# First tap and final product of the prompt convolution groups on GpSimd, the keys' scale in the recurrence

**Trace summary.** How to read it: one execution, slowest core, us unless ns; L and a number is a source line. 1 busy time by engine, 2 the same in 40 slices (tenths; PEclk the granted TensorE clock), 3 DMA queues, 4 the chain that set the end, 5 groups by cost and what they waited for, 6 DMA issues and landing times.

```text
span 3964.8 us, 55928 instructions; the slowest of 8 cores (3946.8 to 3964.8 us)
## 1 busy us (share of the span) xinstructions
PE 3865.8 (98%) x22890; PEld 1893.5 (48%) x22890; DVE 1382.1 (35%) x2502; ACT 1330.5 (34%) x2505; POOL 261.5 (7%) x496
## 2 busy tenths in 40 slices
PE   7889999999999999999999999999999999999998
PEld 3444444444454444444544444454444455555554
DVE  4335764125234422243344222233542421411112
ACT  4445775104343322124333321152443311111112
POOL 0000000000000000000000000000000000000000
PEclk9999999999999999999999999999999999999999
DMA  9975579998989899998899899998998897777775
GB/s 191 200 181 141 117 155 203 193 177 152 179 167 166 155 158 194 188 186 156 166 166 165 159 177 196 184 178 153 186 166 160 173 205 135 133 141 136 134 132 129
DMA packets 122845, 657.47 MB, mean 166 GB/s; under 512 B 15012, under 2 KB 37540, under 8 KB 51940
## 3 DMA queue, kind: packets, MB, share of 16 engines
q0 software_dynamic: 70848, 514.92, 76.7%
q1 hardware_dynamic: 33000, 117.28, 8.8%
q10 hardware_dynamic: 18748, 21.70, 2.1%
HBM read 1106.84 MB, written 58.74 MB: 294 GB/s over the span
## 4 chain that ended last, share of the span: by engine, by line
PE 87%; DMA 7%; DVE 3%; ACT 3%; issue 1%; POOL 0%; ACTq 0%; SPq 0%; POOLq 0%; DVEq 0%
PE psb L928 49%; PE psb L948 31%; DMA wslot<-wu 5%; PE psb L936 2%; PE psb L945 1%; DMA hg<-xp 1%; ACT aa L106 1%; PE psb L1046 1%; DMA xt<-xp 1%; ACT rr L106 1%; DMA iS<-aa 0%; DMA fS<-aa 0%; DVE rr L94 0%; DVE rr L91 0%; PE psb L1108 0%
## 5 line engine op out<-in xcount | busy, mean ns | idle before, releaser
L928 PE MATMUL psb<-ht,wslot 128*128 128x512 bf16 x4096 | 901.7, 381 | 10.6 <-DMA wslot<-wu 10.6
L948 PE MATMUL psb<-wslot,aa 128*128 128x512 bf16 x4096 | 900.7, 379 | 0.0
L928 PE MATMUL psb<-uh,wslot 128*128 128x512 bf16 x4032 | 889.0, 380 | 0.0
L928 PEld LDWEIGHTS psb<-ht,wslot 128*128 128x128 bf16 x4096 | 399.5, 98 | 489.9 <-issue 24.6
L948 PEld LDWEIGHTS psb<-wslot,aa 128*128 128x128 bf16 x4096 | 395.6, 98 | 464.9 <-issue 2.2
L928 PEld LDWEIGHTS psb<-uh,wslot 128*128 128x128 bf16 x4032 | 389.9, 98 | 458.1 <-issue 4.6
L1937 POOL DMA_DIRECT2D wslot<-wu x488 | 259.2, 536 | 3646.9 <-PE psb L928 1602.9
L91 DVE TENSOR_TENSOR xt<-psb,xt 128x512 f32<-128x512 f32 x320 | 221.2, 691 | 701.5 <-PE psb L948 701.3
L106 ACT ACTIVATE rq<-psb 128x512 f32<-128x512 f32 x256 | 152.6, 596 | 717.0 <-PE psb L928 708.7
L91 DVE TENSOR_TENSOR rr<-psb,aa 128x512 f32<-128x512 f32 x128 | 88.5, 692 | 500.3 <-PE psb L928 500.3
L106 ACT ACTIVATE aa<-psb 128x512 f32<-128x512 f32 x160 | 95.3, 596 | 497.2 <-PE psb L928 491.5
(11 more groups left out here) (227 smaller groups left out, 2822.1 us busy)
## 6 DMA issues: line engine op xcount, KB each, us to landing
wslot<-wu POOLq DMA_DIRECT2D x488, 1024.0 KB, 15.3
xt<-xp SPq DMA_DIRECT2D x25, 1024.0 KB, 22.3
yp<-xt SPq DMA_DIRECT2D x12, 1024.0 KB, 12.8
ht<-hS SPq DMA_DIRECT2D x20, 512.0 KB, 11.9
fS<-aa SPq DMA_DIRECT2D x8, 1024.0 KB
rr<-fS ACTq DMA_DIRECT2D x16, 512.0 KB, 16.2
vS<-aa SPq DMA_DIRECT2D x8, 512.0 KB
kS<-aa SPq DMA_DIRECT2D x8, 512.0 KB, 10.6
```

Source lines behind the costliest of these rows:

```text
L928: ins = nc.tensor.matmul(out, lhsT=w(kw0 + i, j * 128, (j + 1) * 128), rhs=src[:, :, kc, :] if src.blocked else src[:, kc, 0:n], start=(i ...
L948: ins = nc.tensor.matmul(PSF(bank_of(g), 0, 512, m), lhsT=src[:, b, kc, :] if src.blocked else src[:, kc, b * m:(b + 1) * m], rhs=w(kc, 0, ...
```

**Starting point.**

- median of 3 runs: 3990.49 us (3983.03 to 4106.4)
- the profiled execution: 3965.85 us, its span 3964.8 us
- PE busy: 3865.8 us, 98%
- VectorE busy: 1382.1 us, 35%
- ScalarE busy: 1330.5 us, 34%
- GpSimd busy: 261.5 us, 7% (issuing loads)
- spans of the 8 cores: 3946.8 to 3964.8 us, granted clock 0.992 to 0.995

**Task.**

```python
def _causal_conv(x_pad, w, b):            # CONV_W = 4 taps, depthwise
    T = x_pad.shape[1] - CONV_W + 1
    out = b
    for i in range(CONV_W):
        out = out + x_pad[:, i:i + T] * w[i]
    return out
...
    qk_pad = jnp.concatenate([conv_prev.astype(qk_pre.dtype), qk_pre], axis=1)
    new_conv = qk_pad[:, -(CONV_W - 1):]
    qk = jax.nn.silu(_causal_conv(qk_pad, w_conv, b_conv))
    q_m, k_m = jnp.split(qk.astype(f32), 2, axis=-1)
    q_m = q_m.reshape(B, T, H_M, DH_M)
    k_m = k_m.reshape(B, T, H_M, DH_M) * (DH_M ** -0.5)      # DH_M = 256: 1/16
...
        s = jnp.einsum('bhld,bhsd->bhls', qc, kc) * jnp.exp(dlog - m_t[..., None])
...
        C_new = decay[..., None, None] * C + jnp.einsum('bhs,bhsv,bhsd->bhvd', wgt, vc, kc)
        n_new = decay[..., None] * n + jnp.einsum('bhs,bhsd->bhd', wgt, kc)
```

**Patch.** In a prompt convolution group the last tap with the bias moves from ScalarE to GpSimd, and the product of accumulator and sigmoid from VectorE to GpSimd. [...] The groups of the running streams stay on VectorE. GpSimd now walks the list of steps: before each prompt convolution group it issues the loads whose slot was freed by a unit that ended before this group, in the old order. Waits on a finished product now go to GpSimd's semaphore, VectorE's, or both (`products_done`). Hunks that only put `products_done` in place of the wait are cut.

```diff
@@ -887,6 +888,14 @@
     evac = lambda g: ad if groups[g][1] == "act" else vd
     four = lambda g: PSF(bank_of(g), 0, 256).rearrange("p (a b) -> p a b", a=4)
     by_j = lambda st: st[:].rearrange("p n j l -> p j n l")
+    conv_of = {s[6]: s[1].p for s in steps if s[0] == "conv"}
+
+    def products_done(queue, c):
+        for sem, prompt in ((gd, True), (vd, False)):
+            done = [i for i in range(1, c + 1) if conv_of[i] == prompt]
+            if done:
+                queue.wait_ge(*sem.at("silu", done[-1]))
+
     over = lambda ap, n: ap.unsqueeze(2).broadcast_to([128, ap.shape[1], n])
     pair = lambda g, i: psb[bank_of(g)][64 * i:64 * i + 64, 0:256]
     gate_psum = lambda g, b: psb[bank_of(g)][32 * b:32 * b + 8, 0:128]
...
@@ -1251,19 +1260,12 @@
                     act.wait_ge(*vd.at("acc", was["pad"]))
                 n = 1 if T.p else 8
                 act.copy(out=pad[:, :, 3:3 + sl], in_=PSF(bank_of(g), 0, n * sl).rearrange("p (a b) -> p a b", a=n)).then_inc(*ad("free", g))
-                if not T.p:
-                    continue
-                act.wait_ge(*ad.last())
-                if was["acc"]:
-                    act.wait_ge(*vd.at("silu", was["acc"]))
-                A(out=acc[:], in_=pad[:, :, 3:3 + sl], func=AF.Identity, scale=par[:, PO_WCONV + c16 * 4 + 3:PO_WCONV + c16 * 4 + 4],
-                  bias=par[:, PO_BCONV + c16:PO_BCONV + c16 + 1]).then_inc(*ad("acc", c))
             elif k == "silu":
                 _, T, kind, u, j, c, cv, place, was, slot = s
                 pad, acc, sg, sl = conv_views(T, cv, place)
                 act.wait_ge(*vd.at("acc", c))
                 if was["sg"]:
-                    act.wait_ge(*vd.at("silu", was["sg"]))
+                    products_done(act, was["sg"])
                 sigmoid(sg[:], acc[:], sg[:], "sg", c)
             elif k == "qh":
                 _, T, u, j, g, slot = s
...
@@ -1620,7 +1622,7 @@
                 dve.wait_ge(*ad.at("free", g))
                 dve.wait_ge(*vd.at("head", c))
                 COPY((hist_p if T.p else tail_s)[:, c16, :, :], pad[:, :, sl:sl + 3]).then_inc(*vd("tail", c))
-                dve.wait_ge(*ad.at("acc", c))
+                dve.wait_ge(*gd.at("acc", c))
                 for i in (2, 1, 0):
                     STT(acc[:], pad[:, :, i:i + sl], wc(i), acc[:], ALU.mult, ALU.add).then_inc(*(vd("acc", c) if i == 0 else vd("acc", c, i)))
                     if i:
...
@@ -1628,19 +1630,14 @@
             elif k == "silu":
                 _, T, kind, u, j, c, cv, place, was, slot = s
                 pad, acc, sg, sl = conv_views(T, cv, place)
-                dst = stage(T, slot[0], BF16, T.NB, 4, T.LB)[:, :, j, :]
-                by_block = lambda v: v[:].rearrange("p a b -> p (a b)").rearrange("p (a b) -> p a b", a=T.NB)
-                dve.wait_ge(*ad.at("sg", c))
-                for name, *key in slot[2]:
-                    dve.wait_ge(*SLOT[name].at(*key))
                 if not T.p:
+                    dve.wait_ge(*ad.at("sg", c))
+                    for name, *key in slot[2]:
+                        dve.wait_ge(*SLOT[name].at(*key))
                     jnl = lambda v: v[:].rearrange("p (j n) l -> p j n l", j=4)
                     st = stage(T, slot[0], BF16, T.NB, 4, T.LB)
                     for n in range(2):
-                        STT(st[:, n, :, :], jnl(acc)[:, :, n, :], 1.0 if kind == "Q" else 1.0 / 16.0, jnl(sg)[:, :, n, :],
-                            ALU.mult, ALU.mult).then_inc(*(vd("silu", c) if n else vd("half", c)))
-                    continue
-                STT(dst, by_block(acc), 1.0 if kind == "Q" else 1.0 / 16.0, by_block(sg), ALU.mult, ALU.mult).then_inc(*vd("silu", c))
+                        TT(st[:, n, :, :], jnl(acc)[:, :, n, :], jnl(sg)[:, :, n, :], ALU.mult).then_inc(*(vd("silu", c) if n else vd("half", c)))
             elif k == "norm.scale":
                 job = s[1]
                 x, xn, dst, LB, sc, gcol, t0 = norm_of(job)
...
@@ -1810,10 +1807,11 @@
                 kw, Dt, Pt, isb, hnum, hm_tm, sqj = rm_views(LB)
                 dve.wait_ge(*pr.at("kT", *t))
                 dve.wait_ge(*vr.at("gtm", T.id))
-                TT(kw[l, :, :], PSB(6, 0, 1024, LB).rearrange("p (a c) -> p a c", a=4), gtm[l, b, 4:8].unsqueeze(2).broadcast_to([LB, 4, 256]),
-                   ALU.mult).then_inc(*vr("kw", *t))
+                STT(kw[l, :, :], PSB(6, 0, 1024, LB).rearrange("p (a c) -> p a c", a=4), 1.0 / 16.0, gtm[l, b, 4:8].unsqueeze(2).broadcast_to([LB, 4, 256]),
+                    ALU.mult, ALU.mult).then_inc(*vr("kw", *t))
                 dve.wait_ge(*ar.at("D", *t))
-                TT(Pt[l, :, :], PSF(4, 0, 512, LB).rearrange("p (a c) -> p a c", a=4)[:, :, 0:LB], Dt[l, :, :], ALU.mult).then_inc(*vr("P", *t))
+                STT(Pt[l, :, :], PSF(4, 0, 512, LB).rearrange("p (a c) -> p a c", a=4)[:, :, 0:LB], 1.0 / 16.0, Dt[l, :, :],
+                    ALU.mult, ALU.mult).then_inc(*vr("P", *t))
             elif k == "rm.num":
                 _, T, b, hp = s
                 LB, l, t = T.LB, slice(0, T.LB), (T.id, b)
...
@@ -1926,7 +1924,8 @@
 
     def gpsimd_program():
         pool = Queue(nc.gpsimd)
-        for h in range(2 * len(order)):
+
+        def load_half(h):
             i = h % NHALF
             if h == 2:
                 for b in range(1, 4):
...
@@ -1939,6 +1938,37 @@
             if h == NHALF - 1:
                 nc.gpsimd.dma_start(out=wif[:].rearrange("p a b -> p (a b)"), in_=wif_d).then_inc(*Q["wif"]("wif"))
 
+        loaded = 0
+        for s in steps:
+            k = s[0]
+            if k not in ("conv", "silu") or not s[1].p:
+                continue
+            T, kind, u, j = s[1:5]
+            c16 = u * 4 + j + (0 if kind == "Q" else 8)
+            if k == "conv":
+                g, c, cv, place, was = s[5:10]
+                while loaded < 2 * len(order) and (loaded < NHALF or unit_end[(loaded - NHALF) // 2] < g):
+                    load_half(loaded)
+                    loaded += 1
+                pad, acc, sg, sl = conv_views(T, cv, place)
+                pool.wait_ge(*ad.at("free", g))
+                if was["acc"]:
+                    products_done(pool, was["acc"])
+                pool.wait_ge(*Q["par"].at("par"))
+                nc.gpsimd.tensor_scalar(out=acc[:], in0=pad[:, :, 3:3 + sl], scalar1=par[:, PO_WCONV + c16 * 4 + 3:PO_WCONV + c16 * 4 + 4],
+                                        scalar2=par[:, PO_BCONV + c16:PO_BCONV + c16 + 1], op0=ALU.mult, op1=ALU.add).then_inc(*gd("acc", c))
+            else:
+                c, cv, place, was, slot = s[5:10]
+                pad, acc, sg, sl = conv_views(T, cv, place)
+                dst = stage(T, slot[0], BF16, T.NB, 4, T.LB)[:, :, j, :]
+                by_block = lambda v: v[:].rearrange("p a b -> p (a b)").rearrange("p (a b) -> p a b", a=T.NB)
+                pool.wait_ge(*ad.at("sg", c))
+                for name, *key in slot[2]:
+                    pool.wait_ge(*SLOT[name].at(*key))
+                nc.gpsimd.tensor_tensor(out=dst, in0=by_block(acc), in1=by_block(sg), op=ALU.mult).then_inc(*gd("silu", c))
+        for h in range(loaded, 2 * len(order)):
+            load_half(h)
+
     def sync_program():
         sp = Queue(nc.sync)
         x_user = {("x0", b): ("n1", 0, b) for b in range(4)}
...
@@ -2004,7 +2034,7 @@
             elif k == "silu" and s[4] == 3:
                 _, T, kind, u, j, c, cv, place, was, slot = s
                 dst = (kS if kind == "K" else qS)[T.id]
-                sp.wait_ge(*vd.at("silu", c))
+                sp.wait_ge(*(gd if T.p else vd).at("silu", c))
                 store(slot, dst[:, u].rearrange("p b c l -> p (b c l)"), stage(T, slot[0], BF16, T.NB, 4, T.LB).flat, kind, T.id, u)
             elif k == "qh.store":
                 _, T, u, slot = s
```

More of the change, by code:

```diff
@@ L793, in emit @@
     vd, vr, vn = new("dve_dense", 1), new("dve_rec", 1), new("dve_norm", 1)
+    gd = new("pool_dense", 1)
     W = [new(f"dq_w{i}", 16) for i in range(NHALF)]
@@ L1217, in inputs_free @@
                 if silu_before[i]:
-                    act.wait_ge(*vd.at("silu", silu_before[i]))
+                    products_done(act, silu_before[i])
                 if u_before[i]:
@@ L1301, in scalar_program @@
                 if not T.p:
-                    act.wait_ge(*vd.at("silu", silu_before[i_step]))
+                    products_done(act, silu_before[i_step])
                 if T.p:
@@ L1607, in vector_program @@
                     if was["acc"]:
-                        dve.wait_ge(*vd.at("silu", was["acc"]))
+                        products_done(dve, was["acc"])
                     if was["sg"]:
-                        dve.wait_ge(*vd.at("silu", was["sg"]))
+                        products_done(dve, was["sg"])
                     TT(by4(acc[:]), by4(pad[:, :, 3:35]), wide(taps[:, :, 3]), ALU.mult).then_inc(*vd("tap", c, 3))
@@ L1959, in inputs_free @@
                 if silu_before[i]:
```

(4 more changed lines are left out.)

**Effect.** The edit cost 0.6% of the run time.

| | before | after |
|---|---|---|
| median of 4 runs | 3987.18 us | 4112.68 us |
| lowest | 3983.03 us | 4006.44 us |
| highest | 4106.4 us | 4435.01 us |
| profiled execution | 3965.85 us | 4006.44 us |
| spans of the 8 cores, mean | 3956 us | 3997 us |

The change made the kernel slower by 0.6%: the ratio to the kernel before is 1.006, with a 95% interval of 1.0038 to 1.0082, which is about 24 us. The median of 4112.68 us has two runs in it in which one die ran at a lower clock (4209.78 and 4435.01 us); that state strikes the kernel before as well, and the comparison leaves it out. A later run of the changed kernel on another chip gave 1.007 (1.0054 to 1.0087). The profiled execution of the kernel before took 17 us less than the lowest of its four timed runs, so the two profiles lie 41 us apart, and a loss is told by the ratios alone.

What follows compares the result with a forecast made beforehand. PE was taken as the bound, busy for 98% of the span. With 0 to 5 us gained and 0 to 8 us lost, the sum was put at about 1 us off 3990: 3989 us, between 3972 and 4010 us.

Steps and rivals of the forecast that it cites:

- What bounds the kernel: Whole span: PE bounds the kernel, busy for 98%; its waits for weight loads are 25.0 us in all.
- The relief of the two engines: Prompt convolution groups: 52 us off ScalarE and 44 us off VectorE, nearly all off the path; 0 to 5 us gained.
- GpSimd's speed: Prompt groups: at twice the old times, an estimate, GpSimd needs 3.0 us a group against PE's 3.68 us and keeps up.
- The late loads: Weight loads behind a unit's last product: about 8 us late for some 12 units, 0 to 8 us lost.
- two units of slack: Later weight loads: median of 15.3 us to landing, against two units, 28 us or more, of slack.
- The 1/16: The 1/16 rides on two operations that exist already; no time was counted for it.
- The strongest way to the other side: Each of 12 late loads passed whole to PE, 8 us each: 96 us, 4086 us; slower by over 2% given 0.05.

**Why the prediction was wrong, and where it was right.**

**The main cause.** The kernel is slower because GpSimd's work slows and delays VectorE's, and PE waits for VectorE's recurrence steps that come after it. Of a group's four taps (multiply-adds) GpSimd makes the first and VectorE the other three, and VectorE's third tap ends 4.5 us after ScalarE's copy out of the PSUM bank in place of 3.3 us, while PE makes a group in about 3.5 us. VectorE's steps of the recurrence stand behind the taps in its order, so they come late, and PE, which runs projection and recurrence in one order, waits for them. With the product on GpSimd and every weight load early, moving the first tap from ScalarE to GpSimd took the kernel from 1.0021 to 1.0062 times the time of before, 16 us, the end of the taps from 3.41 to 4.57 us, and PE's waits for other things than weights from 63.9 to 78.1 us a core. The kernel before with an unused product on GpSimd beside the taps was slower by 0.35%, with all its other work where it was and no load late. Of the 0.62% with every load early the tap makes 0.41%, and 0.21% goes with the product.

**What bounds the kernel: right.** The prediction took PE as the bound. It was busy for 98% of the span before and 97% after, and its waits grew by 31 us a core, enough for the whole loss.

**The relief of the two engines: the step that failed.** The prediction counted 52 us off ScalarE and 44 us off VectorE and took 0 to 5 us of gain from that, through norms and recurrence blocks that would find both engines freer; what the change touches, it said, is not what PE waits for. ScalarE did give up 48 us. VectorE did not: its three remaining taps went from 0.752 to 0.956 and 0.995 us each and took 41 us back. The sum had no term for what GpSimd's work does to VectorE's work beside it, and none for the group's way through one engine more. In its place the runs show 16 us of loss for the tap where the product is on GpSimd as well. PE does not wait for the taps themselves, but it does for the recurrence steps behind them: from 350 to 600 us, beside the recurrence of the first tile, its waits for other things than weights went from 3.8 to 10.2 us.

On the slower taps the Trainium skill states a rule in the page "GPSIMD Engine Reference", section "Key points": GpSimd shares its SBUF interfaces with VectorE and contends with VectorE instructions that have two SBUF inputs. The trace agrees: a tap reads two SBUF tensors and takes 0.751 us alone and 1.31 us with GpSimd's product beside it.

**The slow taps are not the whole of it.** With the product held back until VectorE's taps were done, the taps took 0.75 to 0.76 us again and the kernel stayed slow, 0.8 to 1.0% above before in its three lowest executions, because VectorE then waited 50.7 us for GpSimd's tap in place of 18.9 us. A group can end late through slow taps or through a late start, and both cost. How much one late microsecond costs is not fixed: the taps ended at about 4.4 us in that kernel and in the one with the unused product, which lost 0.35%, and with the tap alone on GpSimd they ended at 3.76 us, later than PE's 3.5 us, for a loss of 0.12%.

**GpSimd's speed: right.** Estimated at twice the old durations, 3.0 us a group, it measured 0.90 us for the tap and about 1.36 us for the product, 2.3 us. It keeps up, as the prediction said; that alone did not make the work free. The Trainium skill, in the section "Engine selection" of the same "GPSIMD Engine Reference", puts two-input work on GpSimd at about twice VectorE's time and one-input work near the full rate. The trace agrees for the product, 1.36 us against 0.68 us on VectorE; the tap, at a median of 0.77 us, can be held only against ScalarE's 0.81 us, and is as fast.

**The late loads: the cost right, the lateness short.** They were forecast at about 8 us late and 0 to 8 us lost, and went out 8 to 14 us late. The kernel before with late loads alone was slower by 0.15%, 6 us, though PE's weight waits rose by 15 us. With every load early the changed kernel gained 3 us, less than the intervals can tell. The prediction argued that they cost little because the DMA engines were full behind 100 us. There it held: with late loads alone, weight waits from 100 to 350 us stayed at 9 us. For the later loads it held a median of 15.3 us to landing to be covered by two units of slack, 28 us or more, and there the waits came, most of all from 600 to 1000 us, 9.1 us in place of 3.0 us. One load makes most of these: it goes out at about 560 us, just before the DMA engines are full (a share of 0.47 from 500 to 550 us and 1.02 from 600 to 650 us in the kernel before), and with it early too they fell from 9.0 to 2.3 us in the changed kernel.

**The 1/16: right.** It rides on two operations of the recurrence, and the larger took 1.224 us before and after.

**The time.** Forecast were 3989 us and a range of 3972 to 4010 us. The two runs that the comparison rests on took 4006.44 us, inside the range, and 4015.59 us, outside. The median of the four, 4112.68 us, lies far outside, which two executions at 4209.78 and 4435.01 us make and no step of the prediction. By its own terms, 0 to 5 us gained and 0 to 8 us lost, the middle of the sum was a loss of 1.5 us, 3992 us and not 3989 us; either misses the loss of 24 us by over 20 us. The strongest way to the other side, 96 us from late loads passed on whole, did not come either.

**What stays open.** With the product alone on GpSimd and every load early 0.21% is left (1.0008 to 1.0033), 0.16% without its highest execution. VectorE's copies of 3 columns beside the product took 25.7 us for 48 in place of 7.7 us, which may be part of it; it was not tried apart. How the later end of a group reaches PE through each recurrence step was not followed step by step.

**What to carry to other kernels.**

Work that is moved to an idle engine is not free for the others. Before moving it, look at what will run beside it, and ask of a chain that repeats once per group whether its end still comes within the time that the bounding engine needs for a group; busy shares of 34% and 35% over the whole span hid that from 400 to 600 us VectorE was busy for 141 of 200 us before the change. The comparison is a first look and no sharp limit, as the kernel with the tap alone shows. Two moves that each cost 0.1 to 0.2% cost 0.6% together here, because the one shifts the other's work in time. An engine that issues the loads should issue them ahead of its arithmetic, but the waits this removes need not be the time that comes back.

**What the runs showed of the hardware.**

- With GpSimd's two-input product beside it, VectorE's three-operand tap of 128x512 in f32 took 1.31 us on average in place of 0.751 us, and up to 1.87 us; GpSimd's product grew from 1.27 us to as much as 1.77 us.
- Even a VectorE copy of 128x3 was held up: 1.24 us in place of 0.16 us beside a product of 1.41 us.
- GpSimd's tap, with one tensor input, slowed VectorE's taps less: in the kernel with the tap alone, those with GpSimd's tap beside them took 0.88 us, and in the changed kernel those with only a tap beside them 1.06 us.
- Where GpSimd's product was kept out of the way of VectorE's taps, it took 1.27 us in tiles 0 to 2, in place of 1.33 to 1.36 us in the changed kernel.
- VectorE's product of a 128x1024 operand in bf16 from PSUM took 1.224 us, with a multiplication by a constant in the same instruction and without.
